# Three matmul passes per weight piece, in another order: high activations against both weight halves block by block

## The edit

In `products`, the list of steps of a piece is another: for each block the high activations against the high and then the low weights, and after all blocks the low activations against the high weights. The distinction between fresh activations and others falls away. The number of matmuls, their operands, the halo products and `last_products` are as before.

```diff
--- before.py
+++ after.py
@@ -701,12 +701,11 @@
                 p = PIECES[n]
                 first, last = first_last(p)
 
-                fresh = p.kind == "out" or p.kind == "ff1" and p.c == 0 or p.kind == "ff2" and p.n == 0
-                passes = ["hi hi", "hi lo", "lo hi"] if fresh else ["hi hi", "lo hi", "hi lo"]
+
+                steps = [(kk, "hi", weights) for kk in range(p.nk) for weights in ("hi", "lo")]
+                steps += [(kk, "lo", "hi") for kk in range(p.nk)]
                 pe.wait_ge(w_hi_ready, n + 1)
-                for i in range(3 * p.nk):
-                    kk = i % p.nk
-                    activations, weights = passes[i // p.nk].split()
+                for i, (kk, activations, weights) in enumerate(steps):
                     if middle and i == at:
                         middle()
                     if weights == "hi":
```

## What the kernel has to compute

```python
def reference(x, norm_mix_g, w_in, conv_w, pool_w, pool_scale, w_out,
              norm_mlp_g, w_ff1, w_ff2, norm_final_g):
    for l in range(DEPTH):
        xn = rmsnorm(x, norm_mix_g[l])
        proj = jnp.einsum('bsd,de->bse', xn, w_in[l])
        h = proj[..., 0:CONV_WIDTH]
        gate_b = proj[..., CONV_WIDTH:2 * CONV_WIDTH]
        gate_c = proj[..., 2 * CONV_WIDTH:3 * CONV_WIDTH]
        v = proj[..., 3 * CONV_WIDTH:]
        y_conv = short_gated_conv(h, gate_b, gate_c, conv_w[l])
        y_pool = multiscale_causal_pool(v, pool_w[l], pool_scale[l])
        y = jnp.concatenate([y_conv, y_pool], axis=-1)
        x = x + jnp.einsum('bse,ed->bsd', y, w_out[l])
        xn = rmsnorm(x, norm_mlp_g[l])
        hid = jnp.square(jax.nn.relu(jnp.einsum('bsd,df->bsf', xn, w_ff1[l])))
        x = x + jnp.einsum('bsf,fd->bsd', hid, w_ff2[l])
    return rmsnorm(x, norm_final_g)
```

## The kernel as it stood

| | before |
|---|---|
| median of 3 runs | 173.61 us (173.41 to 174.32) |
| profiled execution | 173.67 us |
| span of its slowest core (core 6) | 172.1 us |
| spans of the eight cores | 168.6 to 172.1 us |
| TensorE matmuls busy | 154.6 us (90%), 696 instructions |
| TensorE weight loads busy | 125.3 us (73%), 696 |
| VectorE busy | 132.1 us (77%), 127 |
| ScalarE busy | 109.7 us (64%), 113 |
| chain that ended last | TensorE 73%, DMA 17%, ScalarE 2%, VectorE 2% |

### Profiler output for the unedited kernel

The page is one execution under the profiler, slowest core; times in us unless marked ns, Lnnn a source line. Parts: engine busy times, 40 slices in busy tenths (PEclk is TensorE's granted clock), DMA queues, the critical chain, the costliest instruction groups (busy, mean ns, idle before and its releaser), DMA issues.

```text
span 172.1 us, 2310 instructions; the slowest of 8 cores (168.6 to 172.1 us)
## 1 busy us (share of the span) xinstructions
PE 154.6 (90%) x696; PEld 125.3 (73%) x696; DVE 132.1 (77%) x127; ACT 109.7 (64%) x113; POOL 8.9 (5%) x24
## 2 busy tenths in 40 slices
PE   6369999936999999999999999999999999999930
PEld 6336868725888788888888888888888888887730
DVE  0145986699677935899999698897986898768983
ACT  3247297873397088386969657985857667739140
POOL 3027600000000000000000000000000000000000
PEclk9956999996999969999999999999999999999996
DMA  4899999999999997578999999999999999990003
GB/s 96 103 282 299 367 315 307 337 337 346 341 324 341 329 307 265 206 244 274 282 299 312 335 333 352 345 310 339 339 322 341 326 333 352 327 325 20 4 0 122
DMA packets 8123, 47.92 MB, mean 278 GB/s; under 512 B 912, under 2 KB 1168, under 8 KB 2864
## 3 DMA queue, kind: packets, MB, share of 16 engines
q1 hardware_dynamic: 7824, 47.45, 85.2%
q10 hardware_dynamic: 288, 0.33, 0.6%
HBM read 47.25 MB, written 0.52 MB: 278 GB/s over the span
## 4 chain that ended last, share of the span: by engine, by line
PE 73%; DMA 17%; issue 2%; ACT 2%; DVE 2%; SPq 1%; DVEq 1%; ACTq 0%
PE bank L718 63%; DMA raw<-w_in 17%; PE bank L755 3%; ACT w_hi L377 2%; PE bank L732 2%; PE bank L746 1%; PE bank L749 1%; PE bank L790 1%; PE bank L789 1%; PE bank L798 1%; DVE w_lo L486 1%; PE bank L820 1%; DVEq L162 0%; ACT z_sb L473 0%; SPq L299 0%
## 5 line engine op out<-in xcount | busy, mean ns | idle before, releaser
L486 DVE TENSOR_TENSOR w_lo<-raw,w_hi 128x2048 fp32r<-128x2048 f32 (+2 forms) x49 | 101.0, 2081 | 17.1 <-ACT w_hi L377 17.0
L377 ACT ACTIVATE w_hi<-raw 128x2048 fp32r<-128x2048 f32 (+2 forms) x49 | 84.2, 1738 | 20.6 <-DMA raw<-w_in 11.6
L718 PE MATMUL bank<-w_hi,xt_hi 128*128 128x512 f32 x96 | 28.3, 411 | 4.5 <-ACT w_hi L377 4.3
L718 PE MATMUL bank<-w_lo,xt_hi 128*128 128x512 f32 x96 | 28.3, 411 | 0.3 <-DVE w_lo L486 0.3
L718 PE MATMUL bank<-w_hi,xt_lo 128*128 128x512 f32 x96 | 27.0, 396 | 0.0
L718 PEld LDWEIGHTS bank<-w_hi,xt_hi 128*128 128x128 f32 x96 | 18.0, 196 | 9.4 <-issue 6.0
L718 PEld LDWEIGHTS bank<-w_lo,xt_hi 128*128 128x128 f32 x96 | 18.4, 196 | 5.4 <-issue 1.9
L718 PE MATMUL bank<-w_lo,y_hi 128*128 128x512 f32 x76 | 21.2, 399 | 0.2
L718 PE MATMUL bank<-w_hi,y_lo 128*128 128x512 f32 x76 | 21.4, 405 | 0.0
L718 PEld LDWEIGHTS bank<-w_hi,xt_lo 128*128 128x128 f32 x96 | 18.2, 191 | 3.8
L718 PE MATMUL bank<-w_hi,y_hi 128*128 128x512 f32 x76 | 20.7, 394 | 0.0
(11 more groups left out here) (101 smaller groups left out, 100.0 us busy)
## 6 DMA issues: line engine op xcount, KB each, us to landing
raw<-w_ff SPq DMA_DIRECT2D x31, 1024.0 KB, 10.7
raw<-w_in SPq DMA_DIRECT2D x6, 1024.0 KB, 17.2
raw<-w_out SPq DMA_DIRECT2D x4, 1024.0 KB, 13.6
raw<-w_in SPq DMA_DIRECT2D x3, 512.0 KB, 12.1
relu<-x_t SPq DMA_DIRECT2D x2, 256.0 KB, 6.6
raw<-w_in SPq DMA_DIRECT2D x2, 256.0 KB, 7.9
raw<-w_ff SPq DMA_DIRECT2D x1, 512.0 KB, 11.8
raw<-w_ff SPq DMA_DIRECT2D x2, 256.0 KB, 12.1
```

The lines of the kernel that those rows point to most:

```text
L377: nc.scalar.activation(split_of(w_hi, n), raw_of(n), ACT.Copy).then_inc(w_hi_ready, 1)
L486: nc.vector.tensor_tensor(split_of(w_lo, n), raw_of(n), split_of(w_hi, n).bitcast(F32), ALU.subtract).then_inc(w_lo_ready, 1)
L718: done = nc.tensor.matmul(target(p), stationary, moving, start=first and i == 0, stop=last and i == 3 * p.nk - 1)
```

## On the chip

New time over old: 1.0044, so close to no change.

With the new order the kernel takes 174.82 us (median) against 173.99 us for the kernel before, measured beside it. The ratio is 1.0044, 95% interval 1.0025 to 1.0064: slower by 0.77 us. The ratios leave out executions in which cores of one die ran longer at a lower clock, and those over 1.5% above the fastest execution of the same kernel; where the second rule removes many, the figure over them all is given too.

The account below looks back on a forecast made before the run. TensorE was taken to bound the kernel where the change acts; about 1.4 us lost early would be swallowed, while 1.1 us lost at the end would stay, giving 174.7 us, range 173.3 to 175.9.

Parts of the forecast that it names:

- The end of the sum: Last but one 4-block piece: 1.9 us of idle, then 23 matmuls; last products at 163.41 instead of 162.27 us, 1.1 us more.
- The early loss swallowed: First 4-block piece waits for its low half, about 1.4 us lost, swallowed by TensorE's later 2.45 us idle until c_halo.
- The matmul pace: In the body, 48 matmuls take 11.00 us, 0.229 us each, with no idle between them; every matmul and load is kept.
- a faster pair of equal stationary blocks: Same block loaded twice in a row might trim 15 ns a pair; one way to 172.7 us; chance of faster 0.12.
- The step that failed: After the wait for c_halo at 37.7 us, nothing should have shifted until the 1.1 us loss at the end.
- the likeliest class named: Whole kernel slower by more than half a per cent, chance 0.55; within half a per cent had 0.33.
- a spared low clock: Shorter idle ahead of 40 us might spare the low clock after it; one way to 172.7 us; chance of faster 0.12.
- A clock loss in the tail: A new stall near 156 us could lower the clock at the end, pulling towards slower; no size given.

## Looking back

### Why the prediction was right in its direction and its mechanism, and where it was not

**The cause of the loss.** The change makes the second matmul of a piece want the low half of the weights, where the old order gave TensorE 4 or 8 matmuls to do first. In the last but one 4-block piece the low half isn't ready: ScalarE rounds the high half only after the last relu, VectorE subtracts after that, and all eight cores show TensorE idle for 1.66 us (1.67 on one) with 23 matmuls still to come before the last products, where the old order had 16. From the last run of 48 matmuls to the last products, the kernel before has 26.30 us and the changed one 27.52, 1.22 us more. With the new order in the last two 4-block pieces alone it is 27.54 us and the time is 0.96% (0.68 to 1.24) above before; with only these two put back it is 26.31 us and the loss is gone (means of 172.56 us over twelve executions against 172.88 us for the kernel before). Letting ScalarE round that high half ahead of the last relu and not behind it, with all matmuls in the new order, cut the stall to 0.46 us, the distance to 26.34 us and the time to 172.70 us against 173.15 us (means). So it is the late low half that costs, not the order.

**The end of the sum, right.** The prediction took the old time of the low half's first use, 158.14 us, and put 23 matmuls of 0.229 us behind it: last products at 163.41 us, 1.1 us later. It counted 1.9 us without a new matmul, and the starts show it: 2.14 us from the first to the second, less 0.229 (the trace calls 1.66 us of it idle, because a single matmul's record is longer than its interval). The last products came at 163.59 us on the slowest core, whose body ran 0.1 us later; the remaining 0.08 us are the first matmul behind the wait, whose successor starts 0.31 us after it and not 0.23.

**The early loss swallowed, right but for its size and place.** It was forecast that some 1.4 us lost in the first pieces would vanish in TensorE's later wait for `c_halo`. The first 4-block piece stalls for 0.77 to 1.49 us, by core (0.80 on the slowest), and on seven of eight cores a second stall of 0.24 to 0.28 us follows, which wasn't in the forecast. On the slowest core the wait of 2.45 us shrank to nothing and the transposes behind it started at 37.75 us instead of 37.76. But in the kernel before that wait was 0.74 to 2.45 us, by core, so some cores had less to give than they lost. The average core starts its transposes 0.64 us later in the profile after (36.92 against 36.28 us), and the next wait, for `z_sb`, takes up most of that (38.82 against 38.66 us). With the new order in the first eleven pieces alone the ratio is 0.9996 (0.9968 to 1.0023).

**The matmul pace, right.** The sum kept 0.229 us a matmul, and named a faster pair of equal stationary blocks only as the way to a gain. 48 matmuls take 11.00 us in both orders, and with the new order in the 33 middle pieces alone the ratio is 1.0003 (0.9983 to 1.0023). The Trainium skill (TensorE: Matmul & The Clock Gate, Back-to-back issue gap) has the spacing in a stream of load and matmul pairs set by both operations; that loading the same block twice changes nothing fits this, as 696 loads are there before and after. The page's sustained figure for 512 columns, about 131 ns, is not what this trace shows: it has 229 ns, and that is what a sum has to use.

**The step that failed.** The prediction held that from 40 us on nothing should have shifted, and so forecast 1.1 us in all, 174.7 us from a base of 173.61. Against 173.99 us measured beside it the change costs 0.77 us (ratio 1.0044, 1.0025 to 1.0064). The tail took its full 1.22 us, so some 0.45 us came back elsewhere, and the likeliest class named, slower by over 0.5%, was just missed; the forecast ratio, 174.7 / 173.61 = 1.0063, is at the upper end of the interval. What came back fits what was only named as a way to the other side, a spared low clock, though on the slowest core the runs don't resolve it. These are means over all executions of one occasion but a single one of 189.27 us (new order only in the last two 4-block pieces):

| new order in | executions | mean span of the cores | span of the slowest core | mean granted clock |
|---|---|---|---|---|
| no piece (kernel before) | 29 | 169.53 us | 171.33 us | 0.960 |
| the first eleven | 12 | 168.56 us | 171.16 us | 0.968 |
| the 33 between | 12 | 169.49 us | 171.32 us | 0.960 |
| all but the last two 4-block pieces | 12 | 168.60 us | 171.00 us | 0.969 |
| only the last two 4-block pieces | 5 | 170.84 us | 172.72 us | 0.958 |

So a gain on the average core, 1.0 us, comes with the new order in the first eleven pieces, and the pieces between add nothing to it. In the profile after, the clock at 40 to 44 us is 1.00 on seven of eight cores; in that of before on none:

```profile
core 5: us, PE busy (x) PEld busy (x) DVE busy (x) ACT busy (x) POOL busy (x), PEclk, DMA share, GB/s
40.00:44.00 4.00, 4.00 (x12) 3.32 (x13) 3.79 (x6) 0.60 (x1) 0.00 (x0) 0.50 0.99 330
```

```profile
core 5: us, PE busy (x) PEld busy (x) DVE busy (x) ACT busy (x) POOL busy (x), PEclk, DMA share, GB/s
40.00:44.00 4.00, 4.00 (x20) 3.37 (x21) 3.21 (x5) 1.16 (x3) 0.00 (x0) 1.00 1.02 344
```

The first fence is a 4 us window of core 5 before, the second the same after (the number ahead of the DMA share is the granted clock; 0.50 is the 1.2 GHz level, 1.00 the 2.4 GHz level). 12 matmul records stand against 20 in the same 4 us. Ahead of this window the old order leaves TensorE of this core idle from about 35.4 to 37.5 us, and the new one fills it with matmuls that come later than before: pushed back in part by the early stalls, in part because this core was already 1.2 us later in its transposes at 21 us (22.36 against 21.20). The Trainium skill (TensorE: Matmul & The Clock Gate, What's actually happening) describes the low clock as the default that activity lifts; the two windows of core 5 agree with that.

But the time is that of the slowest core, and on the slowest core after, core 2, the clock at 40 to 44 us was still 0.58, though its transposes didn't wait for `c_halo` at all; on core 0 they waited 0.68 us and the clock was 1.00. So that wait alone doesn't decide it. With the new order in the first eleven pieces alone the slowest core of an execution has a mean granted clock of 0.957, hardly above the 0.955 of the kernel before, and of the 1.0 us that the average core gains it keeps 0.2 us; with the new order everywhere but in the last two 4-block pieces, 0.3 us. Both are within the scatter of the slowest core. The tail's 1.22 us less that 0.3 us leave a loss of 0.9 us, and the measured 0.77 us (0.43 to 1.11 by its interval) agrees with it. What stays open is where the average core's gain sits: the profile of the run with the start alone has the clock of the window at 40 to 44 us at 1.00 on only one of eight cores, so its higher mean clock isn't located there.

**A clock loss in the tail, not there.** The prediction named the new stall near 156 us as a way to a lower clock at the end. The slowest core after shows a granted clock of 1.00 from 152 to 164 us, across the stall.

### What to carry to other kernels

Before an operand's first use is moved ahead, compare in every stage the moment it is ready with the moment it will be wanted, and count the independent matmuls that stand ahead of that wait: where it is late, each one moved behind it costs its full start-to-start time (0.229 us here), and only a later wait that shrinks gives it back. Here seven were moved, 1.60 us, and the next piece's wait for its own low weights, gone with the new order, gave some 0.37 us back. Look at the tail apart from the body, as here two pieces of 49 made the whole loss. If the new order is wanted for its own sake, move the producer first: rounding one piece ahead of one relu took 1.2 us of the stall away.

### What the runs showed of the hardware

- The place of a stall can matter for the clock: the new order in the first eleven pieces alone moved idle time of TensorE from ahead of the transposes (34.6 to 37.8 us, by core) to about 22 to 26 us, and went with a mean granted clock of 0.968 instead of 0.960 and with spans 1.0 us shorter on average, of which the slowest core kept 0.2 us. That the move of the idle time is what lifted the clock is not shown.
- A stall of 1.66 us behind a busy body left the clock of the slowest core at 1.00 from 152 to 164 us. Behind the stalls of 0.46 us (early rounding) and 0.81 us (only the last but one 4-block piece in the old order) the pace was 0.23 us a matmul again.
- The first matmul after a stall takes 0.31 us to the next start, the ones behind it 0.23 us.
- Loading the same stationary block twice in a row runs at the pace of different blocks, 11.00 us for 48.
